# Down projection as seven block products in a streaming encoder layer

### Which function is being tuned?

```python
def layer(x, ...):
    ...
    x = x + (g_a * y_a + g_b * y_b) @ w_o
    h = rms_norm(x, norm2_g)
    f_gate, f_val = jnp.split(h @ w_up, 2, axis=-1)      # 1024 -> 2 x 2816
    f_gate, new_f = causal_dwconv(f_gate, st_f, dw_f)    # 3 taps
    x = x + (jax.nn.silu(f_gate) * f_val) @ w_down       # 2816 -> 1024
```

### What was edited?

For all groups but the last, the down projection of a group (a 1024 x 256 by 256 x 1088 product) is cut into 2 x 2 blocks and done as seven products of block sums (each 512 x 128 by 128 x 544) in place of eight. VectorE makes the sums of weight blocks (S) and of value blocks (T). ScalarE and VectorE split all seven factors into high and low. TensorE writes each product's part of 128 rows as 2 x 272 columns into a ring of four pairs of PSUM banks, and VectorE adds it to one of four quarters of the stream or to one of three sums, which the last group joins to the stream. The gate's convolution, the state copies, one split and the scaling stand between these additions. Buffers are laid out anew; the low part of the up weights overwrites the raw weights, so a load waits for the unit that used the buffer. The core of the diff:

```diff
+    DOWN = [(m, j) for m in range(MH) for j in (M5, M1, M6, M2, M7, M3, M4)]
+    ND = len(DOWN)
+    RING = [CHUNKS + 1, 2 * CHUNKS, CHUNKS - 1, 0]
 ...
+            def load_up(c, n0, i=0, in_place=True):
+                s = n0 % 2
+                if in_place:
+                    sp.wait_ge(unit_done, n0 - 1 + 4 * i)
+                else:
+                    sp.wait_ge(wlo_done, n0 - 1)
 ...
+            def block_product(idx, m, j):
+                w_low, w_k, w_h = W_AT[j]
+                q_low, q_k, q_0, q_h = Q_AT[j]
+                rows = slice(m * P, (m + 1) * P)
+                for c in range(2):
+                    a, b = c * HN // 2, (c + 1) * HN // 2
+                    dst = XYS[:, RING[idx % len(RING)] + c, R0:512]
+                    pe.matmul(dst, wb_hi[:, w_h, rows], qb_hi[:, q_h, a:b], start=True, stop=False)
+                    pe.matmul(dst, wb_hi[:, w_h, rows], q_low[:, q_k, q_0 + a:q_0 + b], start=False, stop=False)
+                    last = pe.matmul(dst, w_low[:, w_k, rows], qb_hi[:, q_h, a:b], start=False, stop=True)
+                last.then_inc(down_done, 1)
 
             def down(group, x_use, y_use):
 ...
-                for m in range(KD):
-                    b, free, uses = ((Y, y_out, y_use), (X, x_out, x_use))[m % 2]
-                    pe.wait_ge(free, uses + m // 2)
-                    for c in range(CHUNKS):
-                        for k in range(2):
-                            last = products(b[:, c, third(c)[0] - c * CW:CW], down_weights(k, m), (q_hi, q_lo),
-                                            third(c), k, k == 0, k == 1)
-                    last.then_inc(down_done, 1)
+                for idx, (m, j) in enumerate(DOWN):
+                    if idx == 2:
+                        pe.wait_ge(x_out, x_use)
+                    if idx >= len(RING):
+                        pe.wait_ge(down_added, ND * group + idx - len(RING) + 1)
+                    block_product(idx, m, j)
 
             def ffn_units(i, **value_unit):
 ...
                 down(i - 1, xb + 1, yb)
-                unit(N_F + 1, 4, i, y_out, yb + 4, KD, h_hi, h_lo)
+                pe.wait_ge(down_added, ND * i - 3)
+                unit(N_F + 1, 4, i, y_out, yb, KD, h_hi, h_lo, w_low=wf_lo, order=(1, 2, 0),
+                     before=lambda c: (lambda k: pe.wait_ge(down_added, ND * i)) if c == 0 else None)
 ...
+            def down_sums(g):
+                dve.wait_ge(wd_in, 16 * g + 16)
+                dve.tensor_tensor(S1, A21, A22, ALU.add).then_inc(ws_done, 1)
+                dve.tensor_tensor(S3, A11, A21, ALU.subtract).then_inc(ws_done, 1)
 ...
+            def add_blocks(g, between):
+                for idx, (m, j) in enumerate(DOWN):
+                    if idx in between:
+                        between[idx]()
+                    dve.wait_ge(down_done, ND * g + idx + 1)
+                    x = ADDED_TO[j][:, m, :].rearrange("p (c n) -> p c n", c=2)
+                    b = RING[idx % len(RING)]
+                    dve.tensor_tensor(x, XYS[:, b:b + 2, R0:512], x, ALU.add).then_inc(down_added, 1)
 ...
+            def ffn_group(i, first=False, last=False):
+                xb, yb = X_F1 - 2 + 2 * i, Y_F1 - 2 + 2 * i
+                gate(2 * i, N_F + 4 * i)
+                between = {4: lambda: keep_state(2 * i, xb), 6: lambda: conv(2 * i, 0), 9: lambda: conv(2 * i, 1),
+                           14: lambda: conv(2 * i, 2), 20: lambda: split_lo(N_F + 2, 4, i, lo=wf_lo),
+                           24: lambda: scale_silu(2 * i)}
+                if first:
+                    for step in between.values():
+                        step()
+                else:
+                    add_blocks(i - 1, between)
+                if last:
+                    dve.wait_ge(down_added, ND * (G - 1))
+                    join(sum6[:, :, :], sum1[:, :, :], 2)
+                    join(C11, sum1[:, :, :], 2)
+                value(2 * i, N_F + 1 + 4 * i, ac if last else qk[:, 0, :])
 ...
+                    join(sum7[:, :, :], sum6[:, :, :], 3)
+                    join(C12, C22, 2)
+                    join(C21, sum7[:, :, :], 5)
+                else:
+                    first_sum(i, yb + 1)
+                    down_sums(i)
+                    first_sum_lo(i)
+                    split_lo(N_F + 3, 4, i, lo=wf_lo)
+                    down_blocks_lo(i)
+                gate(2 * i + 1, N_F + 2 + 4 * i)
 ...
-                    value(2 * i + 1, N_F + 3 + 4 * i)
-                    ffn_lo(2 * i + 1, 1)
+                    value(2 * i + 1, N_F + 3 + 4 * i, qk[:, 1, :])
+                    other_sums(i, yb + 2)
+                    values_lo(i)
+                    split_lo(N_F + 5, 4, i, lo=wf_lo)
```

More of the change, by code:

```diff
@@ L80, in streaming_encoder @@
     S_END = S_FST + 1
+    HN, MH, MW = (W - P0) // 2, KD // 2, KD // 2 * P
+    assert 2 * HN == W - P0 and HN % 4 == 0 and HN // 2 >= 256 and 2 * MW == D
+    M1, M2, M3, M4, M5, M6, M7 = range(7)
+    DOWN = [(m, j) for m in range(MH) for j in (M5, M1, M6, M2, M7, M3, M4)]
+    ND = len(DOWN)
+    RING = [CHUNKS + 1, 2 * CHUNKS, CHUNKS - 1, 0]
+    assert CHUNKS == 3 and ND % len(RING) == 0
+    R0 = 512 - HN // 2
+    assert R0 >= P0
     SKIP = (NT + 1) // 2
@@ L134, in streaming_encoder @@
     stats, _ = place("stats", [P, 64], F32)
+    q_hi, q_at = place("q_hi", [P, KA, W], F32R)
+    q_lo, _ = place("q_lo", [P, KA, W], F32R)
+    mid, mid_at = place("mid", [P, KD * W], F32)
+    res, _ = place("res", [P, KD * W], F32)
+    w_raw, w_raw_at = place("w_raw", [P, 2, KD * P], F32)
+    w_hi, _ = place("w_hi", [P, 2, KD * P], F32R)
+    w_lo, w_lo_at = place("w_lo", [P, 2, KD * P], F32R)
+    t0, _ = place("t0", [P, W], F32)
+    t1, _ = place("t1", [P, W], F32)
+    xr, _ = place("xr", [P, 3 * D], F32)
     U_AT = KD * W - KA * UW
@@ L162, in streaming_encoder, with stack @@
     sq2 = xr[:, 0:SW]
-    sl, ac = xr[:, 0:W], xr[:, W:2 * W]
+    here = [q_at]
+    def stack(name, shape, dtype, over=None):
+        size = 4
+        for n in shape[1:]:
+            size *= n
+        offset = here[0]
+        if over is None:
+            here[0] += -(-size // 32) * 32
+            assert here[0] <= nc.sbuf_usable_end
+        else:
+            offset = over
+        return nc.alloc_sbuf_tensor_at(name, shape, dtype, offset=offset), offset
+    qk, qk_at = stack("qk", [P, 2, W], F32)
+    qk_lo, _ = stack("qk_lo", [P, 2, W], F32R, qk_at)
+    qt, qt_at = stack("qt", [P, 3, HN], F32)
+    qt_lo, _ = stack("qt_lo", [P, 3, HN], F32R, qt_at)
+    qb_hi, qb_at = stack("qb_hi", [P, 7, HN], F32R)
+    sum7, _ = stack("sum7", [P, MH, HN], F32)
+    wk, wk_at = stack("wk", [P, 4, MW], F32)
+    wk_lo, _ = stack("wk_lo", [P, 4, MW], F32R, wk_at)
+    ws, ws_at = stack("ws", [P, 3, MW], F32)
+    ws_lo, _ = stack("ws_lo", [P, 3, MW], F32R, ws_at)
+    wb_hi, wb_at = stack("wb_hi", [P, 7, MW], F32R)
+    assert here[0] <= mid_at + 4 * KD * W
+    wf_lo, _ = stack("wf_lo", [P, 2, KD * P], F32R, w_raw_at)
+    here[0] = w_lo_at
+    tf0, _ = stack("tf0", [P, W], F32)
+    tf1, _ = stack("tf1", [P, W], F32)
+    rb2_t, _ = stack("rb2", [P, W], F32)
+    sum1, _ = stack("sum1", [P, MH, HN], F32)
+    sum6, _ = stack("sum6", [P, MH, HN], F32)
+    qf_hi, _ = stack("qf_hi", [P, 2, W], F32R, qk_at)
+    qf_lo, _ = stack("qf_lo", [P, 2, W], F32R, qb_at)
+    ac_t, _ = stack("ac", [P, W], F32, qt_at)
+    wd_hi, _ = stack("wd_hi", [P, 2, D], F32R, wb_at)
+    gf_t, _ = stack("gf_row", [P, D], F32, ws_at)
+    sq_out, _ = stack("sq_out", [P, D], F32, h_at + 4 * NT * D)
+    rb2, sl, ac, gf_row = rb2_t[:, :], tf1[:, :], ac_t[:, :], gf_t[:, :]
+    wd_raw = wk[:, :, :].rearrange("p b c -> p (b c)")
     ss, ms, rs = stats[:, 0:NT], stats[:, NT:2 * NT], stats[:, 2 * NT:3 * NT]
@@ L318, in _, with load_down @@
                 load(w_o_cols, 2 * P * i + P, N_WO + 1, 2, i)
[L319 to L324, removed]
+            def load_up(c, n0, i=0, in_place=True):
[4 more added lines that the diff above has]
+                    sp.wait_ge(wlo_done, n0 - 1)
+                sp.dma_start(w_raw[:, s, :].rearrange("p (k c) -> p k c", k=KD),
+                             w_up_cols[:, :, bass.ds(c, P)]).then_inc(w_in[s], 16)
+            def load_down(i):
                 sp.dma_start(wd_raw.rearrange("p (k c) -> p k c", k=2),
@@ L328, in _ @@
                              ).then_inc(wd_in, 16)
+            load_up(0, N_F, in_place=False)
+            load_up(DF, N_F + 1, in_place=False)
+            load_up(P, N_F + 2)
+            sp.wait_ge(hlo_done, KD)
+            load_down(0)
+            load_up(DF + P, N_F + 3)
+            with sp.Fori(1, G) as i:
+                load_up(2 * P * i, N_F, i)
+                load_up(DF + 2 * P * i, N_F + 1, i)
+                load_up(2 * P * i + P, N_F + 2, i)
+                sp.wait_ge(down_done, ND * i)
+                load_down(i)
+                load_up(DF + 2 * P * i + P, N_F + 3, i)
```

(177 more changed lines are left out.)

123 lines of the change are left out of this document (46 added, 77 removed).

### What did one profiled run look like?

How to read it: one execution, slowest core, us unless ns; L and a number is a source line. 1 busy time by engine, 2 the same in 40 slices (tenths; PEclk the granted TensorE clock), 3 DMA queues, 4 the chain that set the end, 5 groups by cost and what they waited for, 6 DMA issues and landing times.

```text
span 1473.0 us, 21071 instructions
## 1 busy us (share of the span) xinstructions
PE 1449.7 (98%) x8774; PEld 1442.1 (98%) x8774; DVE 798.9 (54%) x822; ACT 308.8 (21%) x329; POOL 25.7 (2%) x54
## 2 busy tenths in 40 slices
PE   6999999999999999999999999999999999999997
PEld 5999999999999999999999999999999999999997
DVE  5575898855642225346646363646464535364545
ACT  5321111111352224134111111111111111101012
POOL 3000000000000000000000000000000000000001
PEclk9999999999999999999999999999999999999999
DMA  5111111111022222111202020201010101010103
GB/s 190 52 43 43 44 43 43 32 52 45 29 72 72 71 71 65 43 43 66 79 15 71 14 71 14 71 20 65 28 57 28 57 28 57 28 57 28 62 2 122
DMA packets 107899, 77.18 MB, mean 52 GB/s; under 512 B 2470, under 2 KB 101528, under 8 KB 107864
## 3 DMA queue, kind: packets, MB, share of 16 engines
q1 hardware_dynamic: 106631, 72.22, 15.6%
q10 hardware_dynamic: 1232, 4.46, 0.9%
HBM read 72.04 MB, written 4.63 MB: 52 GB/s over the span
## 4 chain that ended last, share of the span: by engine, by line
PE 98%; DVE 1%; DMA 0%; POOL 0%; ACT 0%; issue 0%; SPq 0%
PE X L398 48%; PE Y L398 47%; PE S L560 1%; DMA xr<-in_x_prompt 0%; DVE out_rows L1354 0%; PE Y L453 0%; PE S L508 0%; PE S L666 0%; PE S L526 0%; PE Y L666 0%; POOL stats L376 0%; PE S L453 0%; DVE h_lo L955 0%; ACT h_hi L715 0%; DVE res L1363 0%
## 5 line engine op out<-in xcount | busy, mean ns | idle before, releaser
L398 PE MATMUL X<-h_hi,w_hi 128*128 128x364 f32 (+1 forms) x1056 | 347.6, 329 | 2.6 <-issue 2.4
L398 PE MATMUL X<-h_lo,w_hi 128*128 128x364 f32 (+1 forms) x1056 | 347.1, 329 | 0.0
L398 PE MATMUL X<-h_hi,w_lo 128*128 128x364 f32 (+1 forms) x1056 | 347.1, 329 | 0.0
L398 PE MATMUL Y<-h_hi,w_hi 128*128 128x364 f32 (+3 forms) x1056 | 347.0, 329 | 0.0
L398 PE MATMUL Y<-h_lo,w_hi 128*128 128x364 f32 (+3 forms) x1056 | 346.4, 328 | 0.0
L398 PE MATMUL Y<-h_hi,w_lo 128*128 128x364 f32 (+3 forms) x1056 | 346.3, 328 | 0.0
L955 DVE TENSOR_TENSOR w_lo<-w_raw,w_hi 128x1024 fp32r<-128x1024 f32 (+1 forms) x104 | 118.7, 1142 | 401.8 <-ACT w_hi L702 401.8
L702 ACT ACTIVATE w_hi<-w_raw 128x1024 fp32r<-128x1024 f32 (+1 forms) x104 | 103.3, 994 | 769.5 <-PE Y L398 461.6
L398 PEld LDWEIGHTS X<-h_hi,w_hi 128*128 128x128 f32 x1056 | 199.3, 189 | 3.4 <-issue 2.8
L398 PEld LDWEIGHTS X<-h_lo,w_hi 128*128 128x128 f32 x1056 | 199.1, 189 | 0.0
L398 PEld LDWEIGHTS Y<-h_hi,w_hi 128*128 128x128 f32 x1056 | 198.5, 188 | 0.6 <-issue 0.5
(11 more groups left out here) (166 smaller groups left out, 1379.2 us busy)
## 6 DMA issues: line engine op xcount, KB each, us to landing
w_raw<-in_w_up SPq DMA_DIRECT2D x44, 512.0 KB, 3.7
w_raw<-in_w_in SPq DMA_DIRECT2D x36, 512.0 KB, 3.6
mid<-in_w_down SPq DMA_DIRECT2D x11, 1024.0 KB, 5.8
xr<-in_x_prompt SPq DMA_DIRECT2D x8, 512.0 KB, 4.3
xr<-in_x_prompt ACTq DMA_DIRECT2D x8, 512.0 KB, 4.2
w_raw<-in_w_o SPq DMA_DIRECT2D x8, 512.0 KB, 3.4
out_y_prompt<-out_rows SPq DMA_DIRECT2D x8, 512.0 KB
w_raw<-in_w_b_out SPq DMA_DIRECT2D x8, 256.0 KB, 2.6
```

The lines of the kernel that those rows point to most:

```text
L398: done = pe.matmul(dst, w, act[:, k, cols[0]:cols[1]], start=(first and p == 0), stop=(last and p == 2))
```

### What were the times without the change?

| what | us |
|---|---|
| time, median of three runs | 1474.42 |
| the profiled execution's own time | 1475.11 |
| its span | 1473.0 |
| PE busy (share of the span) | 1449.7 (98%) |
| DVE busy | 798.9 (54%) |
| ACT busy | 308.8 (21%) |
| POOL busy | 25.7 (2%) |

### What was expected?

TensorE bounds the feed-forward stage, but VectorE's additions would set the down projections: +2.5 us over ten groups, +3.6 us in the first group, +0.5 us for closing joins, +6.6 us in all, about 1481 us; 8 in 10 between 1470 and 1492.

### Faster or slower?

The kernel now needs 1.0% more time.

The changed kernel takes 1489.68 us (median of 4 runs, 1488.82 to 1491.18) against 1474.56 us of the kernel before (four runs on the same chip): 1.0104 times as long, 95% interval [1.0086, 1.0121], or 15.1 us more. The forecast was 1481 us, a loss of 6.6 us: the right direction and inside the range, but 8.7 us too small.

What follows compares the result with a forecast made beforehand.

Steps and rivals of the forecast that it cites:

- The saving of TensorE: In each group's down projection, TensorE alone would need about 20.8 us instead of 23.8 us, 30 us over ten groups.
- An addition of 0.63 us: On VectorE in the down projection, adding one 544-wide block product takes about 0.63 us, an estimate with a fixed part.
- VectorE busy for 24.0 us: Per down projection, 8.1 us of other VectorE work plus 15.8 us for 25 additions, a little over the 23.8 us before.
- The handoff: Between VectorE and TensorE at each down projection; counted with VectorE's longer stage as +0.25 us a group, +2.5 us in all.
- The first group: The third unit's split stands behind the gate's convolution, so the unit starts near 695.1 instead of 691.52 us: +3.6 us.
- The closing joins: At the kernel's end, VectorE's joins of the sums to the stream mostly fit into idle time: +0.5 us.
- The way to the other side: Additions cost 0.60 us and the first group hides its split: about 23.0 us a group, 1467 us; faster by over 0.2%: 0.16.

### Why was the prediction right in its sign and wrong in its size?

**The main cause.** The change is slower because TensorE's down projection became bound by VectorE, which needs 24.03 us for its work up to the awaited addition where TensorE alone needs 21.2 us, and the saving turned into waiting. With everything but the gate moved behind the 28 additions the same seven products make the kernel 33.1 us faster, 1456.58 us against 1489.68 us, and 17.3 us faster than the kernel before (1473.85 us beside it). Each group's 28 products need 28 additions on VectorE, and TensorE's next unit waits for the 25th; what was slow is the work placed between these additions, not the seven products themselves. The forecast had a loss of 6.6 us and the span grew by 16.0 us: 6.7 us in the ten down projections, 6.4 us in the first group and 2.8 us at the end. Of the 9.4 us between forecast and span, the handoffs from engine to engine have 4.2 us, the first group 2.8 us and the closing joins 2.3 us.

**The saving of TensorE: right.** The prediction put TensorE's own need at 20.8 us a group instead of 23.8 us. With nothing between the additions the stage took 21.2 us; a matmul of 272 columns costs 126 ns, 0.76 of the 165 ns for about 363 columns, where the columns alone would say 0.75.

**An addition of 0.63 us, and VectorE busy for 24.0 us: right.** The trace has a step of 0.63 us (1032.62 to 1033.25 us) and 24.03 us from the gate's start to the end of the 25th addition (1022.84 to 1046.15 us and its 0.72 us). The Trainium skill, "VectorE: DVE Perf Modes", section on the TRN2 errata, gives an fp32 tensor_tensor add (N+151)/0.96 ns, by which 544 elements take an estimated 724 ns. The trace agrees with 718 ns for one of them, with one input in PSUM; by the step of 0.63 us, an addition costs less, since the next one starts early.

**The handoff: the step that failed, with 4.2 us.** The prediction allowed 0.25 us a group for all that VectorE's lead costs over the 23.8 us of before, 2.5 us in ten groups; 0.2 us of it was VectorE's longer stage, so almost nothing was left for passing the work from one engine to the other. Measured are 0.71 us a group (72.25 less 71.54), 6.7 us over the ten stages. Of it 0.21 us is VectorE's longer stage, as forecast. Then the next unit starts only at 1047.10 us, 0.23 us after the 25th addition has ended, and the four units behind it take 47.95 us up to the end that the next gate waits for, instead of 47.72 us. The rows show where these 0.24 us lie: the unit's first matmul takes a step of 0.25 us (1047.10 to 1047.35 us) instead of 0.17 us, and the gate waits for the last matmul's end, 0.33 us after its start (1022.47 to 1022.80 us, an end that the profile models), while TensorE's own next matmul starts after 0.17 us. So a chain that changes engines loses the overlap of neighbouring matmuls on both sides; this is read from the rows, and no run isolates it. With everything behind the additions, TensorE being the bound, the four units took 47.72 us again.

**The first group: half seen, 2.6 us missed.** The prediction had the third unit start near 695.1 us because its split stands behind the gate's convolution; it started at 695.34 us. What was not in the sum is that TensorE's granted clock was lower behind this stop: it was 1.00 of 2.4 GHz ahead of the wait of 3.79 us, 0.50 (the lower level, 1.2 GHz) right behind it and 0.78 on average over the next 12 us, and 216 matmuls took 38.4 us instead of 35.8 us. With only that split put back ahead of the gate the clock there was 1.00 and the kernel took 1483.69 us, 6.0 us less. This is the direction that the Trainium skill, "TensorE: Matmul & The Clock Gate", section "What's actually happening", states: "the default state is throttled, and activity releases the throttle."

**The closing joins: 0.5 us forecast, 2.8 us measured.** The prediction thought that they fit into idle time. Three of 2.34 us stand between the last split and the second gate of the last group and push it 2.3 us behind the end of its unit. With these three moved to an idle stretch the last group took 79.5 us instead of 80.9 us, 1.4 us less (one run). Most of the rest lies, by the chain of that run, in the closing additions with the two joins among them, which take 1.3 us longer than before; no run took these two out.

**The way to the other side.** It was put as additions of 0.60 us and a hidden split in the first group, 1467 us. Neither came. The way that does lead there (1456.58 us), moving the work that isn't urgent behind the additions, was not in the prediction's view: it took the order of VectorE's steps as given.

### What carries over to other kernels?

A saving on the busiest engine is worth what its partner leaves of it: add up, stage by stage, the partner's work that must come ahead of the release, and place everything that is not needed for that release behind it. Here that order alone decided between 15.1 us lost and 17.3 us won, and the faster of the two still had the wait of 3.8 us in the first group; the order without that wait was not run together with it. Beside the sum, look at the longest single block between two releases: with a ring of four products of 0.75 us, a block of 2.35 us still made TensorE stand for 1.50 us in each group after the awaited addition had been brought 1.35 us ahead of the unit that waits for it. With this block moved as well, the period of a group fell from 70.97 to 69.20 us. A one-off wait of a matmul stream should be priced with the slower clock behind it as well, where the trace shows one: here 2.6 us behind a wait of 3.8 us.

### What did the runs show of the hardware?

- The cost of the clock behind the same wait of 3.79 us was not the same in each run: the 216 matmuls after it took 38.4 us in the changed kernel and 38.3 us in two other runs, but 37.6 us in another two, where 35.8 us is the time at full clock. The stop costs 1.8 to 2.6 us beyond itself. Behind a wait of 1.49 us in a down projection it showed no such cost: the clock stayed at 1.00 (1022.80 to 1047.00 us of the changed kernel).
- A matmul of 272 columns behind a weight load of its own for each starts every 126 ns, one of 320 every 146 ns (before, 24 of them from 1427.07 to 1430.58 us), one of 364 every 166 ns. That is 0.46 ns a column at each size, so no cost of the weight loads shows in this range.
